# A decoder layer on 8 cores: the order of two normalisations and a cast in the down stage, and the tiles at which the cache units run

### What is the reference?

```python
def trunk_layer(x, ...):
    h = x @ w_in
    ...
    o, S = gla_recurrence(...)                       # tiles of the recurrence stage
    ...
    yb = dilated_attention(qs, keys, vals, ...)      # for the sample rows: over the caches ("units")
    ...
    x = layer_norm(ALPHA * x + m @ w_out, ln1_g, ln1_b)          # x1
    f, conv_new = conv_ffn(x, conv_prev, w_up, conv_w, conv_b, w_down)
    # f = (gelu(conv(a)) * u) @ w_down                            the down stage begins with this product
    x = layer_norm(ALPHA * x + f, ln2_g, ln2_b)                  # x2
    x = layer_norm(ALPHA * x + jax.nn.sigmoid(x @ w_ple_gate) * (pe @ w_ple_proj), ln3_g, ln3_b)   # y
```

### Which lines change?

In the down stage VectorE norms x2 of tile t directly after its moments, and y of tile t-2 directly after its own. ScalarE casts x2 of tile t-1, not t-2, in iteration t, ahead of the deviation of tile t; the deviation of y of tile t-2 moves into iteration t from t+1, behind the gates; and one-element activations (`ahead`) stand where a function table is to change. In the recurrence stage units 0 and 1 run two tiles later, units 2 to 9 one tile later; `KV_AT` stays, while the loads tied to `UNIT_LIST` move with it.

```diff
-            st2 = T(st, "st2", (128, 2, 16))
+            st2 = T(st, "st2", (128, 2, 16)); spare = T(st, "spare", (128, 64))
...
-        UNIT_LIST = [14, 30, 45, 49, 51, 53, 55, 57, 59, 61]
+        UNIT_LIST = [16, 32, 46, 50, 52, 54, 56, 58, 60, 62]
...
             spread = lambda name, i: deviation(act, name, i, 128, st2[:, 0 if name == "x2" else 1, :])
+            count = iter(range(64))
+
+            def ahead(f):
+                n = next(count)
+                a.activation(spare[:, n:n + 1], flag[:], f, bias=EPS)
+
             L = NDT - 1
             for t in range(L):
                 if t >= 2:
-                    cast(t - 2); copy(t - 2)
-                if t >= 3:
-                    spread("y", t - 3)
+                    copy(t - 2)
+                if t >= 1:
+                    cast(t - 1)
                 spread("x2", t)
                 if t >= 2:
-                    gates(t - 2)
-            cast(L - 2); copy(L - 2); spread("y", L - 3)
-            gates(L - 2); cast(L - 1); copy(L - 1); spread("y", L - 2)
-            spread("x2", L); gates(L - 1)
+                    gates(t - 2); ahead(AF.Ln); spread("y", t - 2)
+            copy(L - 2); cast(L - 1)
+            gates(L - 2); ahead(AF.Ln)
+            copy(L - 1); spread("y", L - 2)
+            spread("x2", L); gates(L - 1); ahead(AF.Ln)
             cast(L); copy(L); spread("y", L - 1)
-            gates(L); spread("y", L)
+            ahead(AF.Sigmoid); gates(L); ahead(AF.Ln); spread("y", L)
...
             for t in range(L):
-                second(t)
+                second(t); second_end(t)
                 if t >= 2:
-                    third(t - 2)
-                second_end(t)
-                if t >= 2:
-                    third_end(t - 2)
+                    third(t - 2); third_end(t - 2)
```

### What did one profiled run look like?

The page is one execution under the profiler, slowest core; times in us unless marked ns, Lnnn a source line. Parts: engine busy times, 40 slices in busy tenths (PEclk is TensorE's granted clock), DMA queues, the critical chain, the costliest instruction groups (busy, mean ns, idle before and its releaser), DMA issues.

```text
span 2115.4 us, 44284 instructions; the slowest of 8 cores (2095.3 to 2115.4 us)
## 1 busy us (share of the span) xinstructions
PE 1894.3 (90%) x15786; PEld 1051.5 (50%) x16003; DVE 1319.2 (62%) x2294; ACT 922.1 (44%) x1755; POOL 402.6 (19%) x407
## 2 busy tenths in 40 slices
PE   5899898987788988889999999998899999999994
PEld 3566665665344443455555545544444444444442
DVE  3678687787455655566664333359666666567887
ACT  1344333333443444356654322327755556334434
POOL 1000001000544655011111000004200000033332
PEclk9999999999799999999999999999999999999997
DMA  9776824623767979846666364456344122422221
GB/s 162 119 157 137 148 64 76 113 44 55 136 117 162 205 168 194 153 77 130 131 131 112 72 131 96 96 137 220 121 86 83 31 41 35 109 64 75 74 64 62
DMA packets 77865, 231.99 MB, mean 110 GB/s; under 512 B 9042, under 2 KB 38610, under 8 KB 67284
## 3 DMA queue, kind: packets, MB, share of 16 engines
q0 software_dynamic: 41984, 149.80, 41.7%
q1 hardware_dynamic: 35668, 79.35, 11.4%
HBM read 339.21 MB, written 39.70 MB: 179 GB/s over the span
## 4 chain that ended last, share of the span: by engine, by line
PE 61%; DVE 13%; DMA 10%; issue 9%; ACT 5%; POOL 2%; DVEq 0%; ACTq 0%; POOLq 0%; SPq 0%
PE ps L2195 15%; PE ps L1877 10%; PE ps L539 7%; DMA sb_xr<-kb 7%; PE ps L1233 6%; PE ps L546 5%; DVE sb_rtmp L829 3%; PE ps L1323 3%; PE ps L2345 2%; PE ps L1439 2%; PE ps L2025 1%; DMA kvv<-sb_stV 1%; DVE sb_st L2069 1%; DMA sb_xa<-xa 1%; PE ps L1227 1%
## 5 line engine op out<-in xcount | busy, mean ns | idle before, releaser
L2195 PE MATMUL ps<-sb_xT,sb_r 128*128 128x512 bf16 x1250 | 276.3, 379 | 1.6
L539 PE MATMUL ps<-sb_xa,sb_aw 128*128 128x256 bf16 (+1 forms) x1952 | 223.6, 272 | 30.7 <-DMA sb_xa<-xa 23.6
L539 PEld LDWEIGHTS ps<-sb_xa,sb_aw 128*128 128x128 bf16 x1952 | 184.0, 99 | 70.0 <-issue 38.0
L2195 PEld LDWEIGHTS ps<-sb_xT,sb_r 128*128 128x128 bf16 x1280 | 124.2, 98 | 146.5
L829 DVE TENSOR_TENSOR sb_rtmp<-ps,sb_tab 128x1024 f32<-128x1024 f32 (+1 forms) x106 | 124.2, 1171 | 62.0 <-PE ps L539 57.0
L773 ACT ACTIVATE sb_P<-ps 128x1024 bf16<-128x1024 f32 x96 | 92.9, 1019 | 128.8 <-PE ps L557 128.8
L546 PE MATMUL ps<-sb_aw,sb_xa 128*128 128x512 bf16 x498 | 124.0, 390 | 16.5 <-DVE sb_rtmp L829 10.7
L2272 DVE SCALAR_TENSOR_TENSOR sb_cacc<-sb_aext,sb_cw,sb_cacc 128x512 f32<-128x512 f32 x88 | 66.1, 752 | 101.4 <-ACT sb_cacc L2242 101.2
L1877 PE MATMUL ps<-sb_xT,sb_wm 128*128 128x512 bf16 x487 | 117.4, 380 | 4.9 <-issue 3.5
L1233 PE MATMUL ps<-sb_r,sb_xT 128*128 128x512 bf16 x481 | 120.4, 393 | 1.3 <-issue 0.7
L1323 PE MATMUL ps<-sb_khatH,sb_xT 128*128 128x512 bf16 x374 | 97.7, 385 | 9.3 <-DVE sb_khatH L1665 2.4
(11 more groups left out here) (377 smaller groups left out, 3875.7 us busy)
## 6 DMA issues: line engine op xcount, KB each, us to landing
sb_xT<-xg POOLq DMA_DIRECT2D x16, 1024.0 KB, 10.5
sb_xT<-xk POOLq DMA_DIRECT2D x12, 1024.0 KB, 16.6
sb_kvA<-ka POOLq DMA_DIRECT2D x11, 1024.0 KB, 10.0
sb_kvA<-va POOLq DMA_DIRECT2D x11, 1024.0 KB, 15.2
sb_xa<-xa POOLq DMA_DIRECT2D x10, 1024.0 KB, 15.0
sb_xr<-kb POOLq DMA_DIRECT2D x16, 640.0 KB, 17.2
sb_xr<-vb POOLq DMA_DIRECT2D x16, 640.0 KB, 19.9
sb_r<-wu POOLq DMA_DIRECT2D x20, 512.0 KB, 5.2
```

Source lines behind the costliest of these rows:

```text
L539: ins = t_.matmul(ps[:, a * 256:a * 256 + n], w[0][:, k, (2 * qd + a) * 128:(2 * qd + a + 1) * 128], src(k), start=k == 0, stop=k == 7)
L2195: ins = t_.matmul(ps[:, 0:n], WU(f)[:, k, col:col + 128], xcols(k, c)[:, 0:n], start=k == 0, stop=k == 7)
```

### What were the times without the change?

| | before |
|---|---|
| time, median of 3 runs | 2114.07 us |
| the profiled execution: time / span of its slowest core | 2116.39 / 2115.4 us |
| spans of the 8 cores | 2095.3 to 2115.4 us |
| TensorE (PE) busy | 1894.3 us, 90% |
| VectorE (DVE) busy | 1319.2 us, 62% |
| ScalarE (ACT) busy | 922.1 us, 44% |
| GpSimd (POOL) busy | 402.6 us, 19% |
| chain that ended last, by engine | PE 61%, DVE 13%, DMA 10%, issue 9%, ACT 5%, POOL 2% |

### What happened to the run time?

The edit saved 1.7% of the run time.

The changed kernel took 2079.14 and 2079.29 us, against 2112.98 to 2115.99 us for the kernel before. The ratio is 0.9834 with a 95% interval of 0.9805 to 0.9862. That is faster by 1.7%, so inside the 2% band. Executions in which the cores of a die ran at a lower granted clock are left out of every comparison here. The profiled execution has a span of 2078.1 us on its slowest core, core 4, which was also the slowest before (2115.4 us).

The account below looks back on a forecast made before the run. In the down stage TensorE, nearly full, was held by waits for ScalarE's cast, a step taking 15.81 us against about 14.4 of work. 2114 less 19 (down stage) and 9 (recurrence stage) gave 2086 us, range 2071 to 2105.

Parts of the forecast that it names:

- 9 us from the recurrence stage: Recurrence stage: of 14.1 us TensorE waits for near caches of units 0 to 2, 10 counted, less 1 for unit 10.
- casting a tile ahead takes the cast off the chain: Down stage: the cast stands behind the gates, making TensorE wait 1.39 us a step; casting earlier frees its chain.
- VectorE's idle time is filled by the norm: Down stage: the norm fills the 2.60 us a step that VectorE idles for the gates.
- the preloaded function table: End of the down stage: the table load taken out of the final chain adds about 1 us of gain.
- VectorE's step of about 14 us, just under TensorE's: Steady down stage after the change: VectorE's step estimated at about 14 us, TensorE's own work at about 14.4.
- The overlap with GpSimd: Down stage: it moves to the residual sum, costing about 1 us there instead of 2 at the gain multiply.
- the down term: Down stage: 20.4 us of waits to gain, about 1 for the final table load; 19 counted for small new waits.
- 7.8 stay: Down stage: of 28.2 us of TensorE's waits for the cast, the longest, 7.8 at the last tile, stays.
- new waits: Down stage: small new waits are the reason the gain is counted as only 19 us.
- The 1 us set aside for unit 10: Recurrence stage: 1 us taken off the gain because unit 10 now lies a tile closer to its load.
- The 5.6 us of later units: Recurrence stage: TensorE's 5.6 us of waits for the later units stay.
- The other side: Shifted units' loads stall later tiles by 15 us, VectorE still needs 15.8 a step: about 2120 us; slower by over 2%: chance 0.02.

### Why was the prediction right, and where it was off?

The prediction said 2086 us, from 2071 to 2105, most likely faster by less than 2%: 19 us from the down stage and 9 us from the recurrence stage. Measured were 2079 us and a ratio of 0.9834 (0.9805 to 0.9862).

**The main cause.** The down stage takes 264.4 us instead of 291.3, because its steady step takes 14.26 us instead of 15.81. Before, VectorE's loop set the step: 13.2 us of work with the small gaps between instructions, 1.96 of it time that a gain multiply lost beside GpSimd's bias add, and 2.60 us idle for ScalarE's gates. TensorE waited 1.39 us a step. The changed kernel's loop, 14.02 us, just fits under TensorE's work, and VectorE now waits 0.24 us a step for TensorE. With the whole down stage changed and the cache units at their old tiles, the kernel took 2091.08 us, ratio 0.9858 (0.9821 to 0.9896).

**The mechanism was half right.** The prediction said that casting a tile ahead takes the cast off the chain, and that VectorE's idle time is filled by the norm. It took these for the whole of the steady gain. Casts ahead together with all of ScalarE's new order, but VectorE's old one, left the step at 15.82 us. VectorE's new order alone brought 15.21 us. Both orders without the one-element activations gave 15.21 us again, and a stage of 283.3 us instead of 266.2 with them. The prediction counted the preloaded function table only at the stage's very end, as about 1 us. In truth it is worth 0.95 us in each steady step and 17 us over the stage, some 7 of them in the last tiles. In the new order nothing lies between the moments of y and its norm, so a table load of 1.28 us there falls into VectorE's loop; VectorE idled 1.98 us with it and 0.70 without. With the cast alone put back the step was 14.70 us. So one change of order opened the gap, one removed what fell into it, and one kept the cast out of the way.

**VectorE's step of about 14 us, just under TensorE's:** right, at 14.02 and 14.26 us, though only with the table loaded ahead. The overlap with GpSimd was put at 1 us in the residual sum, where it had cost 2 in the gain multiply. Measured are 1.26 us (2.54 against 1.28) and 1.96 us (3.18 against 1.22). In both kernels VectorE's operation starts while GpSimd's add runs and ends about 1.1 us (before) and 1.15 us (after) behind its end, nearly its whole length alone. By the Trainium skill, "SBUF — State Buffer", section "Who interferes with whom", a VectorE instruction with two SBUF inputs and a GpSimd instruction that reads SBUF cannot run together, and the one that came first holds the other up. The trace agrees: VectorE's multiply by the gates, with an input in PSUM, kept its length beside GpSimd (1.28 us at 1947.88 us), and only the operations with both inputs in SBUF grew.

**The size of the down term was the step that failed: 19 us forecast, 26.9 measured.** The waits were well read: of 28.2 us the prediction let 7.8 stay, and 8.5 stayed (6.4 for the last cast, 2.1 for a copy), a gain of 19.7. The rest was not in the waits:
- 2.7 us: after a wait of 6.14 us, which ended at 2068.04 us, TensorE ran at half of its clock, and eight transposes, eight products of the down projection and four of the embedding took 5.72 us where 3.04 is usual (from the start of the first to the start of what follows). That wait is gone, and so is the slow stretch.
- About 1.8 us: the step without its wait had been 14.42 us (15.81 less 1.39), not 14.26, in eleven steps.
- 2.7 us, not 1: from the last transpose to the end it is 17.96 us instead of 20.69. The last table load (1.28 us) left the chain, and the last residual sum took 1.33 us instead of 2.52.

Together 26.9 us. The forecast had taken 2.4 us off for new waits, and one of 2.1 came.

The granted clock of that stretch in the kernel before is seen in its windows (window, length, busy time of the engines, then PEclk, the mean granted clock as a share of 2.4 GHz):

```profile
core 4: us, PE busy (x) PEld busy (x) DVE busy (x) ACT busy (x) POOL busy (x), PEclk, DMA share, GB/s
...
2068.00:2073.50 5.50, 5.46 (x19) 2.45 (x20) 5.19 (x8) 2.70 (x4) 0.47 (x1) 0.50 0.22 84
2073.60:2077.00 3.40, 3.40 (x17) 1.51 (x16) 3.18 (x1) 1.21 (x1) 2.20 (x1) 1.00 0.00 0
```

It is 0.50 for 5.5 us, the lower level of 1.2 GHz, with TensorE busy throughout, and 1.00 after. In the changed kernel it is 1.00 from 2031 to 2044 us, about the same tile.

**The recurrence stage: 9 us forecast, 10.4 measured on core 4 in the profiles, of which 1.0 lay ahead of the stage.** All waits of TensorE for the near caches of the first three cache units, 14.1 us, vanished, as the prediction said of units that run one or two tiles later behind loads that stay. The prediction counted 10 of them, because the DMA queues are busy there. Between the first and the last product of line 1323 core 4 gained 7.2 us (313.9 instead of 321.1), and 2.2 us more from there to the down stage. The other 7 of the 14.1 us came back as waits for x blocks (6.0 us instead of 3.7) and as small ones on ScalarE and VectorE around the units. With the units moved alone the ratio was 0.9967 (0.9941 to 0.9992), about 7 us. The 1 us set aside for unit 10, a tile closer to its load, was not needed: its first product did not wait. The 5.6 us of later units were 2.9 here and 7.5 in the run with the units moved alone, so no gain there is shown.

**The other side** (both gains eaten, 2120 us) did not come. Of its two conditions, VectorE still at 15.8 us with the overlap was nearest in the kernel without the small activations, at 15.21, and a stall of later tiles by 15 us showed only as 2.3 us more of waits for x blocks.

### What carries over to other kernels?

When two engines hand work to each other in a loop, take the sum over the loop, not the wait that the profile names. Here TensorE's wait was put down to the cast, and moving the cast with all of ScalarE's order left the step at 15.82 us as long as VectorE kept its own. When a new order removes the work between a result (here the moments of a row) and the function that depends on it, look at what ScalarE has to do in that gap: a table load that had been hidden comes into view, and a one-element activation put earlier hides it again. Count a wait of several microseconds at TensorE with the slower clock after it, here 2.7 us behind one of 6.14.

### What did the runs show of the hardware?

- The gains of the two orders do not add up. ScalarE's order alone shortened the stage by 4.1 us, VectorE's alone by 8.1, both together by 25.1 (266.2 us).
- A table load cost ScalarE 1.28 us and nothing more: the activation before it ended at 1945.71 us, the load began at 1945.73, and the Sigmoid behind it at 1947.02. By the Trainium skill, "ScalarE: Activation LUTs", section "What ACT_TABLE_LOAD costs", a switch costs 1283 ns for the load and about 1380 ns for a drain. The load agrees with this trace; the drain is not seen in it, and the measurement decides.
- After a wait of about 2.1 us at the same tile TensorE's granted clock stayed at 1.00 in the changed kernel, and was 0.50 for 3.4 us on the slowest core of the kernel with the whole down stage changed and the units at their old tiles. Sixteen gate products there took 5.30 us instead of 3.61, which is nearly all by which that stage is longer (266.2 us, against 264.4).
- The cores do not start the down stage together, and it changes which ones are late, from one execution to the next. Before, cores 1, 3, 4 and 7 were 14 to 20 us behind core 0; in the changed kernel's profile cores 0, 2, 4 and 6 were behind, while in its other execution cores 1, 3, 5 and 6 had the long spans (2071.1 to 2078.3 us, the others 2057.6 to 2063.9). What sets this was not tried. It makes a gain ahead of the down stage hard to see in the time, as that is the slowest core's.
